# The MLP of a hybrid decoder layer, moved behind the four token blocks and multiplied by one level of Strassen

## Chip, core and metric

The kernel runs on one core of one Trainium2 chip, in one launch. The metric is the device time in microseconds (us). TensorE is called PE in the profile, VectorE DVE, ScalarE ACT, GpSimd POOL and SyncE SP. PEld is the loading of PE's stationary operand.

## What is computed

One decoder layer on 2048 prompt tokens of width 1024, and on 32 sample tokens (8 requests of 4), all in float32:

```python
def decoder_layer(x, ...):
    hn = rmsnorm(x, g_mix)
    z = hn @ w_in                                  # 1024 x 3072
    ...                                            # HGRN2 recurrence and chunked gMLP
    x = x + concatenate([o_hg, o_cm]) @ w_out      # 1024 x 1024
    s = (rmsnorm(x, g_cross) @ w_cq) @ mem_k ...   # 4 heads, 256 memory tokens, softmax
    x = x + ca @ w_co
    hm = rmsnorm(x, g_mlp) @ w_up                  # 1024 x 4096
    x = x + square(relu(hm)) @ w_down              # 4096 x 1024
    return x
y = rmsnorm(x, g_final)
```

The MLP is its last two products. Over the 2048 prompt tokens they are two thirds of the multiplications that use large weights.

## The kernel before

**Precision.** A product of float32 values is made of three products of reduced type: each operand is split into a rounded part (hi) and the rest (lo), and lo x hi, hi x lo and hi x hi are summed in PSUM. A tile of weights is 128x512, held as a pair in one of the 8 slots of `w_ring` (`RING`). One tile takes part in 12 matmuls of 128x512: 4 pieces of 128 columns by 3 parts (`gemm`, L954).

**Blocks.** The prompt is worked off in four blocks of 512 tokens, `first`, `second`, `third` and `last`. Each runs the input projection, the mixer in 8 units, the output projection, the cross attention and then its whole MLP. The MLP goes through 8 slices `e` of 512 hidden columns: `up(e+1)` (8 tiles, 96 matmuls), then `down(e)` in two halves (4 tiles, 48 matmuls each). So a block's MLP has 8 x 192 = 1536 matmuls. PSUM is two tensors of 4 banks, `half[0]` and `half[1]`, which the jobs use by turns (`block_jobs`).

**Between the products.** For each slice ACT takes the relu out of PSUM (L1769), DVE multiplies it with the PSUM value (`relu_square`, L2470), ACT rounds it to `ht_hi` (L1771), DVE subtracts to get `ht_lo` (L2473). DVE adds each half of `down` to the residual `x`, in 4 operations of 128x512 (`add_down`, L2481).

**Weights.** In the block `first` SP loads raw tiles into the 4 slots of `w_raw`, POOL splits each into the ring by two operations (`split`: L871 for hi, L874 for lo), and SP stores the pair to `w_pairs` in HBM. SP loads tile t only when tile t-4 has been split. The three later blocks load finished pairs into the ring, so that POOL has nothing to do in them:

```python
nc.gpsimd.tensor_tensor(w_hi[:, k, :], w_raw[:, s, :], zero[:].to_broadcast([P, 512]), ALU.add)
nc.gpsimd.tensor_tensor(w_lo[:, k, :], w_raw[:, s, :], w_hi[:, k, :].bitcast(F32), ALU.subtract)
```

**Sample tokens.** Their whole layer runs in 26 small steps inside the MLP slices: `sample_products` on PE at up to three points (a, b, c) of an `up` job, `sample_scalar`, `sample_vector`, and `sample_loads` on SP. A product of them (`load_product`) loads 4 MB of raw weights in two transfers of 2 MB; there are 14. The last DVE stage of `last` is `last_rows`, which ends the kernel row by row.

**Order.** Every engine's order is the order in which its function issues, and semaphores with counted events join them. The queue of SP is in order too: a load behind a wait waits.

Of the kernel before, what the change touches and what calls it, by code (L numbers as in the profile page):

```python
# [94 lines left out]
class Event:  # L95
# [27 lines left out]
def block_jobs(last):  # L123

    jobs = [(1, "zf"), (0, "zi"), (1, "zq"), (1, "kt"), (0, "zv"), (0, "zg")]
# [6 lines left out]
    jobs += [(1, ("n3", 0)), (0, ("co", 1)), (0, ("n3", 1)), (1, ("up", 0))]  # L132
    mlp = []
    for e in range(FF // 512 - 1):
        mlp += [("up", e + 1), ("dn", e, 0), ("dn", e, 1)]
    mlp += [("dn", FF // 512 - 1, 0), ("dn", FF // 512 - 1, 1)]
    for i, job in enumerate(mlp):
        if not last and job in (("dn", 6, 1), ("dn", 7, 1)):
            jobs += [(1, ("n1", job[1] - 6))]
        jobs += [(i % 2, job)]  # L140
    return jobs

# [2443 lines left out]
```

## Time and profile before

| | |
|---|---|
| median of 3 runs | 2928.12 us (2924.94 to 2928.5) |
| profiled execution, span | 2925.4 us |
| PE busy | 2885.7 us (99%), 17243 records |
| DVE busy | 1242.1 us (42%) |
| ACT busy | 643.5 us (22%) |
| POOL busy | 455.3 us (16%), nearly all of it in the first 850 us |
| moved by DMA | 675.93 MB, mean 231 GB/s |

The profiled execution has no time of its own besides its span; its span lies 2.7 us below the median of the three timed runs. Busy time is a sum over the whole span. The kernel has stages, and where POOL, DVE and the DMA queues stand against PE is to be read in each of them. A timeline row gives the start and the duration in us, the engine, the line, what is written and read, and, in brackets, how long the engine sat idle before it and for whom.

### The profile page before, as it was taken

Reading aid. Unit: us, or ns where it says so; the run is one execution under the profiler, and the core shown is the slowest. Engines: PE = TensorE matmul, PEld = TensorE weight load, DVE = VectorE, ACT = ScalarE, POOL = GpSimd, SP = SyncE. Lnnn points to the kernel's source line nnn. Section 1 sums busy time; section 2 is a strip of 40 time slices with the busy share of each in tenths; the row PEclk is TensorE's granted clock in tenths of the full one; section 3 lists DMA queues with packets and bytes.
Section 4 is the critical chain, followed back from the end, with each engine's and each line's share of the span. In section 5 each row is a group of like instructions: output and inputs, shape, how many; then the busy total and the mean of one; then the engine's idle time right before and its main releaser. Section 6 shows DMA issues by size and latency. Waiting matters only on the chain.

```text
span 2925.4 us, 40397 instructions
## 1 busy us (share of the span) xinstructions
PE 2885.7 (99%) x17243; PEld 2333.8 (80%) x17243; DVE 1242.1 (42%) x2096; ACT 643.5 (22%) x999; POOL 455.3 (16%) x362
## 2 busy tenths in 40 slices
PE   8999999999999999999999999999999999999998
PEld 7787887777888888788888888877778888877787
DVE  5578434453354633322243743222234473322233
ACT  4436222110124311011123422101012341211011
POOL 0184407888810000000000000000000000000000
PEclk9999999999999999999999999999999999999999
DMA  8895758989965456665666455566767545567654
GB/s 312 310 313 199 291 187 294 356 288 310 331 244 173 159 183 202 223 233 195 227 213 225 143 176 183 203 249 254 264 246 269 175 153 190 179 228 285 234 193 149
DMA packets 207677, 675.93 MB, mean 231 GB/s; under 512 B 22864, under 2 KB 28240, under 8 KB 207504
## 3 DMA queue, kind: packets, MB, share of 16 engines
q1 hardware_dynamic: 200480, 662.72, 64.5%
q10 hardware_dynamic: 7024, 10.68, 1.0%
q8 instruction: 136, 2.23, 0.3%
q14 instruction: 37, 0.30, 0.0%
HBM read 542.84 MB, written 130.48 MB: 230 GB/s over the span
## 4 chain that ended last, share of the span: by engine, by line
PE 90%; DVE 6%; ACT 1%; DMA 1%; SPq 1%; issue 0%; ACTq 0%; DVEq 0%
PE half L954 82%; PE half L962 2%; PE half L1283 2%; PE half L1095 1%; DVE lvl L2247 1%; DVE lvl L2260 1%; PE half L971 1%; PE half L1163 1%; PE half L1293 0%; DMA mem_raw<-in_w_ck 0%; SPq L600 0%; DMA w_pairs<-stage 0%; DVE stats L2349 0%; DVE w_ring L1935 0%; PE half L1119 0%
## 5 line engine op out<-in xcount | busy, mean ns | idle before, releaser
L954 PE MATMUL half<-a_hi,w_ring 128*128 128x512 f32 x2560 | 822.7, 397 | 0.0
L954 PE MATMUL half<-w_ring,a_hi 128*128 128x512 f32 x2176 | 676.9, 392 | 0.0
L954 PE MATMUL half<-w_ring,ht_hi 128*128 128x512 f32 x2016 | 626.6, 392 | 0.0
L954 PEld LDWEIGHTS half<-a_hi,w_ring 128*128 128x128 f32 x2560 | 480.2, 188 | 131.7 <-issue 14.3
L954 PE MATMUL half<-a_lo,w_ring 128*128 128x512 f32 x1280 | 505.4, 395 | 0.0
L954 PEld LDWEIGHTS half<-w_ring,a_hi 128*128 128x128 f32 x2176 | 409.8, 188 | 89.8
L954 PEld LDWEIGHTS half<-w_ring,ht_hi 128*128 128x128 f32 x2016 | 378.9, 188 | 82.6
L954 PE MATMUL half<-w_ring,a_lo 128*128 128x512 f32 x1088 | 433.3, 398 | 6.1 <-DVE a_lo L1848 3.6
L954 PE MATMUL half<-w_ring,ht_lo 128*128 128x512 f32 x1008 | 395.3, 392 | 0.5 <-DVE ht_lo L2473 0.5
L2481 DVE SCALAR_TENSOR_TENSOR x<-half,rstd,x 128x512 f32<-128x512 f32 x252 | 171.8, 745 | 300.5 <-PE half L954 300.5
L954 PEld LDWEIGHTS half<-a_lo,w_ring 128*128 128x128 f32 x1280 | 240.2, 188 | 56.1
L954 PEld LDWEIGHTS half<-w_ring,a_lo 128*128 128x128 f32 x1088 | 205.0, 188 | 52.7 <-issue 5.0
L871 POOL TENSOR_TENSOR w_ring<-w_raw,zero 128x512 fp32r<-128x512 f32 x165 | 187.6, 1137 | 294.6 <-PE half L971 126.2
L874 POOL TENSOR_TENSOR w_ring<-w_raw,w_ring 128x512 fp32r<-128x512 f32 x165 | 223.7, 1356 | 12.9
L954 PEld LDWEIGHTS half<-w_ring,ht_lo 128*128 128x128 f32 x1008 | 189.4, 188 | 43.6 <-DVE ht_lo L2473 0.9
L1769 ACT ACTIVATE relu<-half 128x2048 f32<-128x2048 f32 x32 | 60.3, 1883 | 660.0 <-PE half L954 653.9
L2470 DVE TENSOR_TENSOR relu<-relu,half 128x2048 f32<-128x2048 f32 x32 | 73.2, 2288 | 292.2 <-ACT relu L1769 292.2
L954 PE MATMUL half<-w_ring,b_hi 128*128 128x512 f32 x512 | 158.7, 391 | 0.0
L1469 ACT ACTIVATE a_hi<-half 128x2048 fp32r<-128x2048 f32 (+1 forms) x30 | 54.8, 1825 | 440.9 <-PE half L962 440.9
L1848 DVE TENSOR_TENSOR a_lo<-half,a_hi 128x2048 fp32r<-128x2048 f32 (+1 forms) x30 | 66.6, 2220 | 198.4 <-ACT a_hi L1469 198.4
L954 PEld LDWEIGHTS half<-w_ring,b_hi 128*128 128x128 f32 x512 | 96.2, 188 | 21.3
L2473 DVE TENSOR_TENSOR ht_lo<-relu,ht_hi 128x2048 fp32r<-128x2048 f32 x32 | 75.1, 2348 | 63.2 <-ACT ht_hi L1771 63.2
(309 smaller groups left out, 2478.5 us busy)
## 6 DMA issues: line engine op xcount, KB each, us to landing
w_ring<-w_pairs SPq DMA_DIRECT2D x704, 512.0 KB, 3.3
w_pairs<-w_ring SPq DMA_DIRECT2D x192, 512.0 KB, 5.0
w_pairs<-stage SPq DMA_DIRECT2D x16, 1024.0 KB, 5.4
w_raw<-in_w_up SPq DMA_DIRECT2D x64, 256.0 KB, 4.5
w_raw<-in_w_down SPq DMA_DIRECT2D x64, 256.0 KB, 4.0
w_s<-in_w_up SPq DMA_DIRECT2D x8, 2048.0 KB, 12.1
w_s<-in_w_down SPq DMA_DIRECT2D x8, 2048.0 KB, 11.5
w_raw<-in_w_in SPq DMA_DIRECT2D x48, 256.0 KB, 4.1
```

The costliest lines, as they stand in the source:

```text
L871: nc.gpsimd.tensor_tensor(w_hi[:, k, :], w_raw[:, s, :], zero[:].to_broadcast([P, 512]), ALU.add).then_inc(w_rounded, 1)
L874: nc.gpsimd.tensor_tensor(w_lo[:, k, :], w_raw[:, s, :], w_hi[:, k, :].bitcast(F32), ALU.subtract).then_inc(w_split.sem, 1)
L954: m = nc.tensor.matmul(ps[:, j, :], l, r, start=(i == 0 and q == 0), stop=(i == tiles_in - 1 and q == 2))
L962: m = nc.tensor.transpose(ps[:, bank0 + i // 4, (i % 4) * P:(i % 4) * P + P], t, ident[:])
L971: m = nc.tensor.matmul(out, l, r, start=(first and i == 0), stop=(last and i == 2))
L1283: m = nc.tensor.matmul(ps[rows, 0, :], src[:, k, :], w_s[k // 4][:, k % 4, c * 512:c * 512 + 512], start=(k < 2), stop=(k >= KD - 2))
L1469: nc.scalar.activation(dst, src, ACT.Copy, scale=scale).then_inc(hi_ready.sem, 1)
L1769: nc.scalar.activation(relu[:], out_of(pos, ("up", e))[:], ACT.Relu).then_inc(relu_ready.sem, 1)
L1848: ins = nc.vector.tensor_tensor(dst, src, hi.bitcast(F32), ALU.subtract)
L2470: nc.vector.tensor_tensor(relu[:], relu[:], out_of(pos, ("up", e))[:], ALU.mult).then_inc(sq_ready.sem, 1)
L2473: nc.vector.tensor_tensor(ht_lo[e % 2][:], relu[:], ht_hi[e % 2][:].bitcast(F32), ALU.subtract).then_inc(evacuated_of(pos, ("up", e)), 1)
L2481: ins = nc.vector.scalar_tensor_tensor(xc, out_of(pos, ("dn", e, c))[:, t, :], rstd[:, 24 + t:25 + t], xc, ALU.mult, ALU.add)
```

## The change

The MLP leaves the blocks. A block now ends with `co`, the output product of the attention. Its residual `x` goes to HBM (`x_rows_h`), and the transposed rows that enter the MLP go to HBM as raw float32 (`xt_h`). Behind the four blocks stand four phases, `up0`, `up1`, `down0` and `down1`, each over 1024 tokens. A phase has 4 units (`GU`), and a unit is one level of Strassen in the form with 7 products (`NQ`): it multiplies a 1024x1024 piece of weights by a 1024x1024 piece of activations, as 7 products of 512x512x512 in the place of 8. Each product has 4 tiles of weights (`KQ`) and 48 matmuls. There are 4 x 4 x 7 = 112 products, which take 5376 matmuls where the MLP had 6144.

The rest of the work goes like this:

- **Weights.** Of the 7 weight operands of a unit 3 are raw pieces and 4 are sums. POOL makes the sums in the blocks `second` to `last`, in 32 sets of 4 operations of 128x512 (L1074 to L1079), from loads of 1 MB, and SP stores them raw to `w_sums`. In the phases SP loads every tile raw (256 KB), and POOL splits all 112 x 4 = 448 tiles (L1086, L1089). Pairs are stored and loaded again only for the blocks' own weights.
- **Activations.** The four raw pieces `raws` (128x2048 each, 1 MB) of a unit are loaded on ACT's queue. DVE makes 4 sums of them in a unit (L2880). ACT rounds each of the 7 operands to hi (`operand_high`), and DVE subtracts to get lo (`operand_low`, L2907).
- **Results.** The products accumulate in PSUM along a chain where they can. In the up phases ACT copies four of seven out to `quads`, DVE adds three (`up_added`, L2925) and squares three (`up_squared`, L2932); the squares go to HBM (`ht_h`). In the down phases DVE adds all seven (`down_added`, L2946) to the residual, which is loaded into `quads`. ACT sums the squares of the final norm and scales and stores the rows.
- **Sample steps.** The same 26 steps stand in the products n = 4, 7, 11, 14, ... 91 (`SAMPLE_AT`). Of a product's 4 tiles, point a comes after the first, and b and c after the third (for four steps b comes after the second). Their loads are issued three products later, between two tiles of `w_raw`.
- **Next block.** The norm of the next block's rows (`n1`), which was made under the end of the MLP, is made under the softmax and `co`.

The core of the diff:

```diff
+def big_jobs(pos):
+    jobs = [((n + 1) % 2, ("x", n // NQ, n % NQ)) for n in range(SLOTS)]
...
+            def big_product(n):
...
+                ps = begin(pos, job)
+                pe.wait_ge(*in_big(operand_ready, n))
+                hi, lo = operand[n % 2]
...
+                for k in range(KQ):
+                    s = (t0 + k) % RING
+                    pe.wait_ge(w_split.sem, w_split.at(pos, t0 + k))
...
-            with pool.Fori(0, (W_TILES["first"] - FOLD1) // RING) as g:
+            with pool.Fori(0, len(BIG) * SLOTS * KQ // RING) as g:
                 for k in range(RING):
-                    split(g, k, FOLD0, FOLD1, after - first)
+                    s = k % RAW
+                    pool.wait_ge(w_in[s].sem, g * (16 * RING // RAW) + (w_in[s].at("up0", 0) + 16 * (k // RAW)))
+                    pool.wait_ge(w_used.sem, g * RING + (w_used.at("up0", k) - RING))
+                    nc.gpsimd.tensor_tensor(w_hi[:, k, :], w_raw[:, s, :], zero[:].to_broadcast([P, 512]),
+                                            ALU.add).then_inc(w_rounded, 1)
+                    pool.wait_ge(w_rounded, g * RING + (rounded + k + 1))
+                    nc.gpsimd.tensor_tensor(w_lo[:, k, :], w_raw[:, s, :], w_hi[:, k, :].bitcast(F32),
+                                            ALU.subtract).then_inc(w_split.sem, 1)
...
-                def relu_square(e):
-                    dve.wait_ge(relu_ready.sem, relu_ready.at(pos, e))
-                    nc.vector.tensor_tensor(relu[:], relu[:], out_of(pos, ("up", e))[:], ALU.mult
-                                            ).then_inc(sq_ready.sem, 1)
-                    dve.wait_ge(ht_hi_ready.sem, ht_hi_ready.at(pos, e))
-                    nc.vector.tensor_tensor(ht_lo[e % 2][:], relu[:], ht_hi[e % 2][:].bitcast(F32),
-                                            ALU.subtract).then_inc(evacuated_of(pos, ("up", e)), 1)
...
+            def summed(dst, a, b, op):
+                nc.vector.tensor_tensor(dst, a[:], b[:], op).then_inc(sums_ready.sem, 1)
...
+            def operand_low(n):
...
+                nc.vector.tensor_tensor(lo[:], src, hi[:].bitcast(F32), ALU.subtract).then_inc(operand_ready.sem, 1)
+            def raw_sums(n):
...
+                summed(raws[2][:], raws[0], raws[2], ALU.subtract)
+                dve.wait_ge(*sums_done(unit, 1))
+                summed(raws[0][:], raws[3], raws[2], ALU.subtract)
+            def up_added(e):
...
+                nc.vector.tensor_tensor(quads[q][:], out_of(pos, job)[:], quads[q][:], ALU.add
+                                        ).then_inc(evacuated_of(pos, job), 1)
+            def up_squared(e):
...
+                nc.vector.scalar_tensor_tensor(quads[q][:], quads[q][:], 0.0, quads[q][:], ALU.max, ALU.mult
+                                               ).then_inc(h_ready.sem, 1)
...
+            def slot(n):
...
+                if m < TOTAL:
+                    operand_sum(m)
+                if e < 2 * SLOTS:
+                    if e % NQ in (3, 4, 5):
+                        up_added(e)
+                else:
+                    down_added(e)
+                if m < TOTAL:
+                    operand_low(m)
+                    if m % NQ == 1:
+                        raw_sums(m)
+                if n in SAMPLE_AT:
+                    sample_vector(n, *SAMPLE_AT[n])
+                if e < 2 * SLOTS and e % NQ in (3, 4, 5):
+                    up_squared(e)
...
+                    for k in range(KQ):
...
+                        sp.wait_ge(w_split.sem, w_split.at(pos, t) - RAW)
+                        sp.dma_start(w_raw[:, s, :], big_tile(a, g, i, k)).then_inc(w_in[s].sem, 16)
+                        if k == 1 and a * SLOTS + n - 3 in SAMPLE_AT:
+                            key = SAMPLE_AT[a * SLOTS + n - 3]
+                            sample_loads(*key)
```

**Two places where instructions move.** The first is DVE in the MLP. Before, in the block `third`, one slice is 192 matmuls of PE, and `relu_s`, `hts` are the sample step:

```order
L2470 TENSOR_TENSOR relu<-relu,half 128x2048
L2473 TENSOR_TENSOR ht_lo<-relu,ht_hi 128x2048
L2481 SCALAR_TENSOR_TENSOR x<-half,rstd,x 128x512 x8
L2042 COPY relu_s<-half 32x512 x2
L2046 TENSOR_TENSOR relu_s<-half,relu_s 32x512 x2
L2231 SCALAR_TENSOR_TENSOR relu_s<-relu_s 32x512 x2
L1927 COPY hts<-half 128x256
```

Now, in the third unit of `up0`, the following stretch stands beside some 5 products (240 matmuls); `vm` and `s` are the sample step:

```order
L2907 TENSOR_TENSOR pair_lo<-raws,pair_hi 128x2048
L2880 TENSOR_TENSOR sum<-raws 128x2048
L2907 TENSOR_TENSOR pair_lo<-sum,pair_hi 128x2048
L2907 TENSOR_TENSOR pair_lo<-raws,pair_hi 128x2048
L2925 TENSOR_TENSOR quad<-half,quad 128x2048
L2907 TENSOR_TENSOR pair_lo<-raws,pair_hi 128x2048
L2556 TENSOR_TENSOR vm<-v_s,own 128x1024
L2564 TENSOR_TENSOR s<-half,s 128x4x128 x8
L2932 SCALAR_TENSOR_TENSOR quad<-quad 128x2048
L2925 TENSOR_TENSOR quad<-half,quad 128x2048
L2907 TENSOR_TENSOR pair_lo<-raws,pair_hi 128x2048
L2932 SCALAR_TENSOR_TENSOR quad<-quad 128x2048
```

In a slice one operation of 128x2048 read SBUF alone (`ht_lo`) and the others read `half`, which is PSUM. Now 8 of the 10 of that size read nothing but SBUF. Over the phases there are 112 of `pair_lo`, 64 of `sum` and `raws`, and 24 squares, together 200; the MLP before had 32, the `ht_lo`.

The second place is the queue of SP in the last two blocks' MLP. Before, in `third`:

```order
L611 DMA w_ring<-w_pairs 128x1024 x16
L762 DMA w_s<-in_w_co 128x4x1024 x2
L611 DMA w_ring<-w_pairs 128x1024 x16
L762 DMA w_s<-in_w_up 128x4x1024 x2
L611 DMA w_ring<-w_pairs 128x1024 x16
```

Now, in `up0`:

```order
L911 DMA w_raw<-in_w_up 128x512 x2
L922 DMA w_s<-in_w_in 128x4x1024 x2
L911 DMA w_raw<-in_w_up 128x512 x2
L911 DMA w_raw<-w_sums 128x512 x8
L911 DMA w_raw<-in_w_up 128x512 x2
L922 DMA w_s<-in_w_in 128x4x1024 x2
L911 DMA w_raw<-in_w_up 128x512 x2
```

Finished pairs went straight into the ring with 8 slots. Now every tile of the MLP, in all four phases, goes through the 4 slots of `w_raw` and through POOL.

## Rows read from the trace of the kernel before

**Rows 1.** The page: busy time by engine, and the chain that ended last.

```profile
PE 2885.7 (99%) x17243; PEld 2333.8 (80%) x17243; DVE 1242.1 (42%) x2096; ACT 643.5 (22%) x999; POOL 455.3 (16%) x362
...
PE 90%; DVE 6%; ACT 1%; DMA 1%; SPq 1%; issue 0%; ACTq 0%; DVEq 0%
```

**Rows 2.** The chain in order of time (start, us, what): one MLP slice without sample work.

```profile
2672.71 44.59 PE half L954 x192
```

**Rows 3.** Timeline, PE: each block's last transposes before its MLP, and its MLP's end.

```profile
459.75 0.60 PE L962 MATMUL half<-ident,xg 128*128 128x128 f32 x4
...
833.73 0.62 PE L954 MATMUL half<-w_ring,ht_hi 128*128 128x512 f32 x2
...
1148.12 1.91 PE L962 MATMUL half<-ident,xg 128*128 128x128 f32 x16
...
1535.83 0.62 PE L954 MATMUL half<-w_ring,ht_hi 128*128 128x512 f32 x2
...
1850.20 1.91 PE L962 MATMUL half<-ident,xg 128*128 128x128 f32 x16
...
2230.90 0.62 PE L954 MATMUL half<-w_ring,ht_hi 128*128 128x512 f32 x2
...
2544.92 1.91 PE L962 MATMUL half<-ident,xg 128*128 128x128 f32 x16
...
2915.74 0.62 PE L1233 MATMUL half<-w_ring,ht_hi 128*128 128x512 f32 x2
```

**Rows 4.** Timeline, POOL in the block first: one tile, and the start of the next.

```profile
434.10 1.04 POOL L871 TENSOR_TENSOR w_ring<-w_raw,zero 128x512 fp32r<-128x512 f32 x1 [88.42 <-DMA w_raw<-in_w_up]
435.22 1.29 POOL L874 TENSOR_TENSOR w_ring<-w_raw,w_ring 128x512 fp32r<-128x512 f32 x1
436.47 1.04 POOL L871 TENSOR_TENSOR w_ring<-w_raw,zero 128x512 fp32r<-128x512 f32 x1
```

**Rows 5.** Timeline, POOL: five operations that ran beside `ht_lo`, and one that did not.

```profile
453.09 1.04 POOL L871 TENSOR_TENSOR w_ring<-w_raw,zero 128x512 fp32r<-128x512 f32 x1 [0.33 <-PE half L954]
...
484.38 3.09 POOL L871 TENSOR_TENSOR w_ring<-w_raw,zero 128x512 fp32r<-128x512 f32 x1
...
610.79 3.22 POOL L874 TENSOR_TENSOR w_ring<-w_raw,w_ring 128x512 fp32r<-128x512 f32 x1
...
657.17 3.10 POOL L871 TENSOR_TENSOR w_ring<-w_raw,zero 128x512 fp32r<-128x512 f32 x1
...
703.82 3.23 POOL L874 TENSOR_TENSOR w_ring<-w_raw,w_ring 128x512 fp32r<-128x512 f32 x1
...
792.81 3.15 POOL L871 TENSOR_TENSOR w_ring<-w_raw,zero 128x512 fp32r<-128x512 f32 x1
```

**Rows 6.** Timeline, DVE, in the same stretch.

```profile
453.05 2.29 DVE L2406 TENSOR_TENSOR x<-half,x 128x2048 f32<-128x2048 f32 x1 [4.04 <-PE half L954]
...
483.44 3.13 DVE L2473 TENSOR_TENSOR ht_lo<-relu,ht_hi 128x2048 fp32r<-128x2048 f32 x1 [1.98 <-ACT ht_hi L1771]
```

**Rows 7.** Timeline, POOL: its waits for a raw tile behind sample loads.

```profile
562.18 1.04 POOL L871 TENSOR_TENSOR w_ring<-w_raw,zero 128x512 fp32r<-128x512 f32 x1 [6.42 <-DMA w_raw<-in_w_up]
...
607.29 1.04 POOL L871 TENSOR_TENSOR w_ring<-w_raw,zero 128x512 fp32r<-128x512 f32 x1 [2.59 <-DMA w_raw<-in_w_up]
...
752.19 1.04 POOL L871 TENSOR_TENSOR w_ring<-w_raw,zero 128x512 fp32r<-128x512 f32 x1 [7.53 <-DMA w_raw<-in_w_up]
```

**Rows 8.** The page: ACT's relu, 32 times.

```profile
L1769 ACT ACTIVATE relu<-half 128x2048 f32<-128x2048 f32 x32 | 60.3, 1883 | 660.0 <-PE half L954 653.9
```

**Rows 9.** PE near the start: timeline, then a stretch (length, PE, PEld, DVE, ACT, POOL, clock, DMA).

```profile
14.74 0.77 PE L954 MATMUL half<-w_ring,a_lo 128*128 128x512 f32 x1 [3.57 <-DVE a_lo L1848]
15.30 1.05 PE L954 MATMUL half<-w_ring,a_hi 128*128 128x512 f32 x2
16.16 0.63 PE L954 MATMUL half<-w_ring,a_lo 128*128 128x512 f32 x1
...
10.00:20.00 10.00, 6.41 (x26) 5.12 (x26) 8.34 (x10) 6.02 (x7) 0.00 (x0) 0.83 1.08 346
```

More of the change, by code:

```diff
@@ L120, in next, with block_jobs @@
         return self.n
[L123 to L125 removed]
+def block_jobs(pos):
+    norm3 = [(0, ("n3", c)) for c in range(2)] if pos != "first" else []
+    jobs = [(1, "zf")] + norm3 + [(0, "zi"), (1, "zq"), (1, "kt"), (0, "zv"), (0, "zg")]
     for u in range(UNITS):
@@ L257, in program @@
         b4 = sb("b4", [NS, H])
+        with ExitStack() as z:
+            raws = [sb(f"raws{i}", [P, KQ, BT], F32, z) for i in range(4)]
         a_hi = sb("a_hi", [P, KD, BT], F32R)
@@ new lines, in program @@
+        w_used = event("w_used", prime=RING, **jobs.per(2))
+        pe_done = event("pe_done", **jobs.per(3))
+        evacuated = [event(f"evacuated{h}", prime=1, **jobs.per(h)) for h in range(2)]
+        x_in = event("x_in", block=TT, step=16)
+        nx_in = [event(f"nx_in{i}", mem=2, block=2, last=0, step=16) for i in range(2)]
+        gain_in = event("gain_in", mem=["n1"], block=["n2", "n3"], down0=["y"], step=16)
+        mixers = ["ln", "oa", "ob"]
+        norms = {"mem": ["nm", "n1a", "n1b"], **{b: ["n2", "n1a", "n1b", "n3"] for b in BLOCKS}, "last": ["n2", "n3"],
+                 "down1": ["yb0", "yb1"]}
@@ new lines, in program @@
+        ssq_ready = event("ssq_ready", **norms)
+        all_norms = {**norms, **{b: mixers + norms[b] for b in BLOCKS}, "down0": ["ya", "yb"], "down1": ["ya", "yb0", "yb1"]}
+        var_ready = event("var_ready", **all_norms)
+        rstd0_ready = event("rstd0_ready", **all_norms)
+        n1_rows = [("n1", t) for t in range(TT)]
+        halves = {n: [(n, c) for c in range(2)] for n in ("n2", "n3")}
+        xn_ready = event("xn_ready", mem=[("nm", t) for t in range(MT)] + n1_rows,
+                         block=halves["n2"] + n1_rows + halves["n3"], last=halves["n2"] + halves["n3"])
@@ new lines, in program @@
+        y_squares, y_gained = event("y_squares", down0=4, down1=3), event("y_gained", down0=4, down1=3)
+        y_rstd = event("y_rstd", down0=2, down1=3)
+        y_left = sem("y_left")
+        y_out = [event(f"y_out{i}", step=16, down0=1, down1=4 if i % 2 else 1) for i in range(4)]
+        y_rows = sem("y_rows")
+        rows_done, x_rows, r3_ready = sem("rows_done"), sem("x_rows"), event("r3_ready", block=1)
+        x_ready = [event(f"x_ready{i}", down0=1, down1=0 if i == 3 else 1) for i in range(4)]
```

1021 lines of the change are left out of this document (678 added, 343 removed).

## Prediction

> **What bounds the kernel now.** I read the page first: PE is busy for 2885.7 of 2925.4 us, and the chain that ended last runs for 90% of the span through PE, 6% through DVE [rows 1]. So a matmul that goes is time that goes, as long as nothing else takes PE's place. Then the price of a matmul: a slice of the MLP without sample work is 192 matmuls in 44.59 us, 0.2322 us each [rows 2], hence 12 x 0.2322 = 2.79 us for one tile of weights and 48 x 0.2322 = 11.1 us for one of the new products. Last I looked at the engines that the change loads, in the one stage that already works as the new phases will: the block `first`, where POOL splits raw tiles while PE multiplies them. Undisturbed, a tile takes POOL 436.47 - 434.10 = 2.37 us [rows 4]. That is 85% of PE's 2.79 us. The share of 16% that the page gives POOL hides this, since three blocks of four need nothing from it.
>
> The rows that decide are those on POOL and DVE together. POOL's two operations last 1.04 and 1.29 us alone [rows 4], and 1.04 us also while DVE adds a PSUM tensor to an SBUF tensor (the first row of each group) [rows 5, 6]. While DVE makes `ht_lo`, whose two inputs both lie in SBUF, they last 3.09, 3.22, 3.10, 3.23 and 3.15 us [rows 5]: longer by 2.05, 1.93, 2.06, 1.94 and 2.11, mean **2.02 us**. DVE also waits for POOL: it took 3.13 us [rows 6] where the added operation of the same size took 2.29. Before, there is one such encounter in 16 tiles: 16 x 2.37 + 2.0 = 39.9 us against 44.6 us of PE. It costs nothing.
>
> **What the change removes.** From the last transposes before a block's MLP to the MLP's last matmul it is 374.0, 386.4, 379.4 and 369.5 us (834.35 - 460.35, 1536.45 - 1150.03, 2231.52 - 1852.11, 2916.36 - 2546.83) [rows 3], together 1509.4. Two tiles of `up` lie ahead of these transposes in each block, 4 x 2 x 2.79 = 22.3. All of it leaves the blocks: 1531.7 us, of which 6144 x 0.2322 = 1426.6 are the MLP's matmuls, 6 x 1.91 = 11.5 the transposes of the next block's rows (which stay, under `co`), and the remaining 94 us are the sample steps. Outside the MLP there stay 2925.4 - 1531.7 + 11.5 = 1405.2 us.
>
> **What it adds outside the phases.** (a) At the three seams the rows of `n3` are transposed inside `zf`. The second set must wait until ACT has copied the first out, and ACT stands behind the statistics and the scaling of `x`. Counting the steps by operations of 2.29 us on DVE [rows 6] and 1.9 us on ACT [rows 8] it is about 2 us late each time, 6 us, with 4 more at the entry to `up0`: 10 us. (b) POOL's 128 operations for the sums of weights meet DVE in the mixers, where DVE is 6% of the chain. Bounds: 0, and 128 x 1.3 = 166 us if each held DVE for its whole length and PE with it. Half of them fall outside the mixers, most of the rest where DVE has slack: I take 7 us. (c) The end: before, the span ended 2925.4 - 2916.4 = 9 us behind the last matmul. Now ACT has, beside the last product, 4 squares, 8 scalings and the transfer of the left and upper rows ahead of its last rows; by the same counting it ends about 14 us later. Sum outside: 1405.2 + 10 + 7 + 14 = **1436 us**. The extra traffic to HBM (the residual, the raw rows, the squares, 1 MB each) I cost at nothing: it replaces the pair stores and loads of 512 KB per tile, and POOL's cover is priced below.
>
> **The phases, by PE.** 5376 x 0.2322 = 1248 us, and 94 us of sample steps. The steps get tighter: where a sample step stands in a unit's first product, DVE reaches it only behind a sum, an operand and two more sums, 5 operations or some 12 to 14 us, longer than the 11.1 us of the product. I put 50 us of such waits for the 26 steps. By PE: 1392 us.
>
> **The phases, by POOL.** Pure splitting is 448 x 2.37 = 1062 us. DVE has 200 operations of 128x2048 that read SBUF alone (112 operands, 64 sums, 24 squares); at 2.02 us each they hold POOL for 404 us. The sample steps and the final gain add small ones, 32 us. The Trainium skill would make it more: "SBUF - State Buffer", section "SBUF: two separate sides", says that the pair of ports which the two engines share is locked by one of them for its whole instruction. By that rule each costs the full 2.29 us, 458 us, and the time would be 54 us above mine; the five rows stand 0.2 to 0.4 us below it, and the measurement decides. The rule speaks against this change in kind, and the rows do too.
>
> Then the raw tiles. A sample product loads 4 MB between two tiles, and POOL waited 6.4 and 7.5 us behind such loads, 2.6 behind one of 2 MB [rows 7]. The four raw slots now last longer, since a tile takes POOL (1062 + 404 + 32) / 448 = 3.34 us and not 2.37: 4 x 0.97 = 3.9 us more cover. So 7.0 - 3.9 = 3.1 us for each of the 13 products left in the phases, 40 us, and nothing for the 2 MB loads. Sum: 1062 + 404 + 32 + 40 = 1538. POOL starts 8 tiles ahead (-19), and behind its last tile PE has a whole product (+11): 1530. **POOL, not PE, is the longer one by 138 us.** The two are near each other in the units with sample steps, and a ring of 8 tiles doesn't hide every coincidence; bounds 0 and 50, I take 17. Phases: 1547 us.
>
> **Sum.** 1436 + 1547 = 2983 us of span, 58 us above the profiled 2925.4. The median of the runs lies 2.7 us above that span: **2986 us**. PE is spared 178 us of matmuls, and all of it and more is given to POOL's queue.
>
> DVE is not the bound: per unit of the up phases 14 operations at 2.3 to 3.1 us and 3 additions are 39 to 50 us of some 95. ACT has less. Nor is the change of norms at the seam between `down0` and `down1`: ACT is held there for perhaps 25 us by stores and loads of `quads`, but POOL fills its 8 slots meanwhile and PE catches up at 2.79 us a tile against 3.34.
>
> **Rivals.**
> - *PE stays the bound (faster).* Most of DVE's operations would fall into POOL's pauses or wait themselves for it. For: POOL has 15% of pauses in `first`. Against: a bound engine has none, and in each of the five encounters with POOL at work it was POOL that lost the 2 us. Then 1436 + 1392 = 2828, with the median's offset 2831 us. The point where it turns: the phases must come under 1489 us to beat the old time, which is (1489 - 17 + 8 - 1062 - 32 - 40) / 200 = 1.73 us lost per encounter in place of 2.02.
> - *The clock falls (slower still).* After a wait of 3.57 us near the start the next matmuls come 0.43 us apart ((16.16 - 15.30) / 2), and the granted clock of that stretch is 0.83 [rows 9]: the level of 1.2 GHz. PE will now sit idle for up to 4 us when two DVE operations fall into one tile. At a mean clock of 0.85 the 1392 us of PE become 1638, above POOL's 1547: 3074, or 3077 us. Against it: such waits are short and the work between them long. "TensorE: Matmul & The Clock Gate" of the Trainium skill, section "HAM oscillation - how this bites in real kernels", describes that very pattern, tiles of work with waits between them, each beginning at the low clock; no stage of this trace shows it repeated.
> - *Raw tiles come late.* The extra cover is eaten by the loads of `raws` and stores of squares on the other queue: 13 x 7.0 + 8 x 2.6 = 112 in place of 40, +72 us, 3058 us.
> - *The change doesn't do what it says.* The order shows 768 matmuls fewer of 128x512 and 200 such DVE operations; I give this no chance.
>
> **Chances.** Forecast 0.63, PE-bound 0.17, clock 0.10, late tiles 0.10. The forecast's own range is 2930 to 3045 (outside work 0 to 50 us more or less, 1.9 to 2.3 us per encounter, loads 0 to 80). Leaving out most of the PE-bound case and the top of the clock case gives 2905 to 3085 for 8 in 10. A measurement of this kernel tells 0.2%, about 6 us, from no change. Faster by more: the PE-bound case and the lowest end of the forecast, 0.19. Same: 0.04. Slower: 0.77.
>
> **What would show it.** In the profile after, PE should fall from 99% to about 91% busy, with its waits in the phases put down to POOL's `w_ring`; POOL should be busy nearly all of the last 1540 us, with means near 1.9 us in place of 1.14 and 1.36; each unit of 7 products should take about 95 us in the up phases and 89 in the down phases (28 x 2.37 plus 14 or 11 x 2.02), a few more with sample loads, not 78. The blocks should show 315 us as before. I am wrong if a unit takes under 88 us, if the waits of PE name DVE or ACT, or if the clock in the phases is below 0.95.

## The result, and the profile after

The changed kernel takes **3008.9 us** (median of 4 runs, 3006.4 to 3010.2) against 2927.7 us: ratio 1.0273, 95% interval 1.0259 to 1.0288. It is 81 us slower, inside the predicted range and 23 us above the predicted 2986. The profiled execution has a span of 3008.4 us.

The page of the changed kernel, busy time by engine and the chain that ended last, answers to [rows 1]:

```profile
PE 2802.7 (93%) x16475; PEld 2228.5 (74%) x16475; DVE 1679.2 (56%) x2050; ACT 845.2 (28%) x1155; POOL 1723.0 (57%) x1130
...
PE 60%; DVE 12%; POOL 10%; issue 10%; DMA 4%; ACT 2%; SPq 1%; ACTq 0%; POOLq 0%; DVEq 0%
```

PE has 768 matmuls fewer and 83 us less busy time, and still the span is 83 us longer: PE went from 99% to 93% busy. Its share of the chain fell from 90% to 60%, and what took its place is spread over DVE, POOL, DMA and stretches without a releaser. That spread is the first sign that more than one thing is wrong. The waits of PE (engine, line, releaser: us in all, times, longest) say it more plainly:

```profile
PE half L1435 <- issue: 35.5, 6, 12.0
PE half L1435 <- POOL w_ring L1089: 24.6, 13, 9.2
PE half L1502 <- issue: 18.4, 2, 9.5
PE half L1537 <- DVE dec_s L2497: 17.7, 1, 17.7
PE half L1492 <- DVE quad L2946: 12.7, 4, 6.4
PE half L1180 <- DVE relu_s L2617: 10.0, 3, 5.6
PE half L1462 <- POOL w_ring L1089: 8.4, 1, 8.4
PE half L1604 <- DVE s_all L2592: 7.3, 1, 7.3
```

Before, the longest wait of PE for an operand of the MLP was 0.5 us. Here POOL's `w_ring` has 33 us (24.6 + 8.4); the lines 1502, 1537, 1492, 1180 and 1604 are products and transposes of the sample steps. `issue` stands where the profile shows no releaser, 54 us in eight waits. By DVE's timeline four of the six of L1435 (29 us) end as DVE finishes an operand (`pair_lo`), and the two of L1502 as it has copied the transposed keys of a sample step, behind two sums of `raws`. All gaps of PE over 0.25 us between the last matmul of the blocks (1411.5) and the last one of the kernel (2999.7) sum to 166 us.

POOL's two operations on the MLP's tiles (us in all, mean ns, idle before and its releasers), and four stretches (length, busy PE, PEld, DVE, ACT, POOL, granted clock, DMA share, GB/s):

```profile
L1089 POOL TENSOR_TENSOR w_ring<-w_raw,w_ring 128x512 fp32r<-128x512 f32 x448 | 736.7, 1644 | 35.2
L1086 POOL TENSOR_TENSOR w_ring<-w_raw,zero 128x512 fp32r<-128x512 f32 x448 | 696.0, 1554 | 248.8 <-DMA w_raw<-in_w_up 165.7 <-PE half L1435 53.5 <-DMA w_raw<-in_w_down 29.3
```

```profile
1420.70:2999.70 1579.00, 1422.22 (x6455) 1091.75 (x6455) 894.96 (x516) 361.87 (x311) 1411.95 (x894) 0.94 0.57 196
...
1500.00:1600.00 100.00, 82.26 (x405) 61.06 (x404) 63.77 (x55) 29.52 (x23) 80.86 (x51) 0.91 0.66 235
...
1900.00:2000.00 100.00, 90.53 (x449) 72.10 (x448) 49.09 (x22) 27.54 (x18) 96.28 (x62) 0.95 0.61 205
...
2800.00:2900.00 100.00, 97.69 (x412) 76.74 (x411) 50.93 (x21) 15.32 (x8) 97.49 (x65) 1.00 0.42 135
```

There are **two regimes**. At 2800 there are no sample steps: POOL is busy for 97.5% of the time, PE has small gaps, the clock is 1.00. At 1500 neither engine is full, 82% and 81%, at a clock of 0.91. From POOL's timeline a unit of seven products (28 tiles, from the start of one low part to that of the 28th behind it) lasts 87.5, 105.2, 109.0, 103.1, 102.0, 93.5, 104.5, 102.2 us in the up phases and 92.2, 95.8, 97.2, 96.5, 107.2, 90.1, 90.6, 89.5 us in the down phases. The last three hold no sample products. PE's own work is 78 us a unit, and 7 more with its share of the sample products.

What I had predicted of POOL beside DVE is there to be read. First POOL, then DVE, without sample steps:

```profile
2819.88 1.04 POOL L1086 TENSOR_TENSOR w_ring<-w_raw,zero 128x512 fp32r<-128x512 f32 x1
2821.00 3.43 POOL L1089 TENSOR_TENSOR w_ring<-w_raw,w_ring 128x512 fp32r<-128x512 f32 x1
2824.39 3.09 POOL L1086 TENSOR_TENSOR w_ring<-w_raw,zero 128x512 fp32r<-128x512 f32 x1
2827.55 3.23 POOL L1089 TENSOR_TENSOR w_ring<-w_raw,w_ring 128x512 fp32r<-128x512 f32 x1
2830.74 1.04 POOL L1086 TENSOR_TENSOR w_ring<-w_raw,zero 128x512 fp32r<-128x512 f32 x1
2831.86 3.32 POOL L1089 TENSOR_TENSOR w_ring<-w_raw,w_ring 128x512 fp32r<-128x512 f32 x1
```

```profile
2818.79 2.29 DVE L2946 TENSOR_TENSOR quad<-half,quad 128x2048 f32<-128x2048 f32 x1
2821.00 2.28 DVE L2907 TENSOR_TENSOR pair_lo<-sum,pair_hi 128x2048 fp32r<-128x2048 f32 x1
2823.31 6.31 DVE L2880 TENSOR_TENSOR raws<-raws 128x2048 f32<-128x2048 f32 x2
2829.55 2.28 DVE L2946 TENSOR_TENSOR quad<-half,quad 128x2048 f32<-128x2048 f32 x1
2831.75 2.28 DVE L2907 TENSOR_TENSOR pair_lo<-raws,pair_hi 128x2048 fp32r<-128x2048 f32 x1
```

The two operands and the two sums of `raws` meet four of POOL's operations, which last 3.09 to 3.43 us. The additions that read PSUM meet two, which keep their 1.04 us.

### The profile page after: what moved, and what is told of

Same layout as the page of the kernel before. It is cut to its first block, busy times and chain, and to the rows that moved or that the text cites. A ratio compares the mean times of both kernels' runs of the same rounds, so it can differ in the third digit from the quotient of the medians.

```text
span 3008.4 us, 40808 instructions
## 1 busy us (share of the span) xinstructions
PE 2802.7 (93%) x16475; PEld 2228.5 (74%) x16475; DVE 1679.2 (56%) x2050; ACT 845.2 (28%) x1155; POOL 1723.0 (57%) x1130
## 3 DMA queue, kind: packets, MB, share of 16 engines
q10 hardware_dynamic: 29200, 132.33, 11.7%
## 4 chain that ended last, share of the span: by engine, by line
PE 60%; DVE 12%; POOL 10%; issue 10%; DMA 4%; ACT 2%; SPq 1%; ACTq 0%; POOLq 0%; DVEq 0%
PE half L1146 33%; PE half L1435 20%; POOL w_ring L1086 9%; PE half L1154 2%; DMA w_raw<-in_w_up 2%; POOL w_ring L1089 2%; DVE raws L2880 1%; DVE lvl L2633 1%; PE half L1288 1%; PE half L1492 1%; DVE lvl L2646 1%; DMA w_raw<-in_w_down 1%; DVE pair_lo L2907 1%; PE half L1163 1%; PE half L1363 1%
## 5 line engine op out<-in xcount | busy, mean ns | idle before, releaser
L1086 POOL TENSOR_TENSOR w_ring<-w_raw,zero 128x512 fp32r<-128x512 f32 x448 | 696.0, 1554 | 248.8 <-DMA w_raw<-in_w_up 165.7
L1089 POOL TENSOR_TENSOR w_ring<-w_raw,w_ring 128x512 fp32r<-128x512 f32 x448 | 736.7, 1644 | 35.2
L1435 PE MATMUL half<-pair_hi,w_ring 128*128 128x512 f32 x1792 | 587.3, 406 | 39.9 <-issue 24.2
L1435 PE MATMUL half<-w_ring,pair_hi 128*128 128x512 f32 x1760 | 566.7, 404 | 0.0
L1074 POOL TENSOR_TENSOR w_comb<-w_in_raw 128x512 f32<-128x512 f32 x32 | 43.0, 1342 | 771.2 <-DMA w_in_raw<-in_w_up 417.9
L1146 PEld LDWEIGHTS half<-w_ring,a_hi 128*128 128x128 f32 x2176 | 410.8, 189 | 97.5
L1435 PEld LDWEIGHTS half<-pair_hi,w_ring 128*128 128x128 f32 x1792 | 346.7, 193 | 136.6 <-issue 42.9
L1435 PEld LDWEIGHTS half<-w_ring,pair_hi 128*128 128x128 f32 x1760 | 340.3, 193 | 82.0
L1435 PE MATMUL half<-w_ring,pair_lo 128*128 128x512 f32 x880 | 360.3, 409 | 31.2 <-POOL w_ring L1089 14.0
L1435 PE MATMUL half<-pair_lo,w_ring 128*128 128x512 f32 x896 | 361.7, 404 | 0.0
L2907 DVE TENSOR_TENSOR pair_lo<-raws,pair_hi 128x2048 fp32r<-128x2048 f32 x80 | 208.9, 2611 | 128.4 <-ACT pair_hi L2031 127.7
L2946 DVE TENSOR_TENSOR quad<-half,quad 128x2048 f32<-128x2048 f32 x55 | 126.0, 2291 | 199.6 <-PE half L1435 185.3
L1435 PEld LDWEIGHTS half<-w_ring,pair_lo 128*128 128x128 f32 x880 | 170.3, 193 | 88.3 <-POOL w_ring L1089 23.5
L1435 PEld LDWEIGHTS half<-pair_lo,w_ring 128*128 128x128 f32 x896 | 173.3, 193 | 40.4
L2880 DVE TENSOR_TENSOR sum<-raws 128x2048 f32<-128x2048 f32 x32 | 85.5, 2671 | 151.4 <-PE half L1435 146.7
L1146 PE MATMUL half<-a_hi,w_ring 128*128 128x512 f32 x512 | 163.3, 395 | 0.0
L2907 DVE TENSOR_TENSOR pair_lo<-sum,pair_hi 128x2048 fp32r<-128x2048 f32 x32 | 84.6, 2643 | 71.4 <-ACT pair_hi L2031 71.4
```

The costliest lines, as they stand in the source:

```text
L1074: nc.gpsimd.tensor_tensor(t[:, 0, :], w[:, 1, :], w[:, 0, :], ALU.subtract)
L1146: m = nc.tensor.matmul(ps[:, j, :], l, r, start=(i == 0 and q == 0), stop=(i == tiles_in - 1 and q == 2))
L1435: m = nc.tensor.matmul(ps[:, j, :], l, r, start=(i in FRESH and k == 0 and q == 0), stop=(k == KQ - 1 and q == 2), skip_group_check=i not ...
L2880: nc.vector.tensor_tensor(dst, a[:], b[:], op).then_inc(sums_ready.sem, 1)
L2907: nc.vector.tensor_tensor(lo[:], src, hi[:].bitcast(F32), ALU.subtract).then_inc(operand_ready.sem, 1)
L2946: nc.vector.tensor_tensor(quads[q][:], out_of(pos, job)[:], quads[q][:], ALU.add).then_inc(evacuated_of(pos, job), 1)
```

## The experiments

My theory at first: DVE's operations on SBUF alone hold POOL, and nothing else matters much. Its rivals: the sample steps' handshakes pace most units, and the granted clock.

### e1: ACT makes the high parts

```
-  nc.gpsimd.tensor_tensor(w_hi[:, k, :], w_raw[:, s, :], zero..., ALU.add).then_inc(w_rounded, 1)
+  pool.wait_ge(big_hi, g * RING + (k + 1))
+  nc.scalar.copy(w_hi[:, t % RING, :], w_raw[:, t % RAW, :]).then_inc(big_hi, 1)
```

ACT's copies stand at the end of its slot n, for the tiles of product n + 2.

> ACT makes the hi part of the MLP's weight tiles (448 copies of 128x512), POOL keeps only the lo part. Theory (POOL's two operations per tile, held up by DVE, bound the phases): POOL loses 448 x 1.55 us of its queue, falls well below PE, and PE bounds: 1411 us before the phases, 1248 of matmuls, 94 of sample steps, 50 to 90 of their waits, 9 of tail, so 2815 to 2860 us, below the kernel before. Rival (the sample steps and the chain of operands set the pace, POOL only looks full): under 40 us gained, 2970 to 3010. Rival (the clock): the granted clock stays near 0.95 and PE's matmuls don't get closer, 2900 to 2950.

Measured: 2988.6 us, ratio 1.0201 (1.0186 to 1.0217). Only 20 us came back, the rival's number. The row of POOL, and two stretches:

```profile
L1084 POOL TENSOR_TENSOR w_ring<-w_raw,w_ring 128x512 fp32r<-128x512 f32 x448 | 761.4, 1716 | 903.4 <-ACT w_ring L2024 903.0
```

```profile
1500.00:1600.00 100.00, 82.84 (x385) 59.97 (x384) 45.64 (x51) 41.69 (x47) 41.97 (x27) 0.90 0.64 233
...
2750.00:2890.00 140.00, 140.00 (x599) 112.39 (x598) 72.27 (x31) 55.73 (x66) 97.40 (x55) 1.00 0.51 162
```

POOL lost half of its work (761 us in place of 1433). In the units without sample steps PE is now busy without a gap. In the stretch with them that is shown nothing has changed: 83% busy, clock 0.90. So POOL's hold is real there where I could see it undisturbed, and hardly counts in the thirteen units that carry the steps' products.

### e2 and e3: half the elements, from SBUF and from PSUM

```
e2  -  nc.vector.tensor_tensor(lo[:], src, hi[:]..., ALU.subtract)
    +  nc.vector.tensor_tensor(lo[:, 0:u], src[:, 0:u], hi[:, 0:u]..., ALU.subtract)
e3  -  nc.vector.tensor_tensor(quads[q][:], out_of(pos, job)[:], quads[q][:], ALU.add)
    +  nc.vector.tensor_tensor(quads[q][:, 0:2], out_of(pos, job)[:, 0:2], quads[q][:, 0:2], ALU.add)
```

In e2 `u` is 2 in place of 4 for 131 operations on SBUF (operands, sums and squares); e3 halves the 79 additions that read PSUM.

> 131 of DVE's 200 operations of 128x2048 that read SBUF alone are cut to half their length (operands from raw pieces after the first unit, the sums that stay in raws, the squares); those parts of the MLP are left uncomputed. Theory: each holds POOL for about 1.0 us less, 131 us less in all, 2870 to 2900 us, with PE still waiting for POOL in the long run. Rival (DVE's own time sets the pace): DVE is spared 131 x 1.15 = 150 us, and the time falls by about the same, so this run alone doesn't part them; the next does.

> The 79 additions of DVE that read one input from PSUM (24 in the up phases, 55 in the down phases) are cut to half their length; half of each result is left out. DVE is spared 79 x 1.1 = 87 us. Theory: they never held POOL, so at most 15 us is gained, 2990 to 3010. Rival (DVE's own time or its latency sets the pace): 50 to 90 us gained, 2920 to 2960.

Measured: e2 2941.5 us, ratio 1.0044 (1.0029 to 1.0059), 67 us less than the changed kernel, and 41 above the top of its expected range; e3 3002.8 us, ratio 1.0251 (1.0235 to 1.0267), 6 us less. POOL's rows of e2 and then of e3:

```profile
L1089 POOL TENSOR_TENSOR w_ring<-w_raw,w_ring 128x512 fp32r<-128x512 f32 x448 | 679.9, 1518 | 35.1
L1086 POOL TENSOR_TENSOR w_ring<-w_raw,zero 128x512 fp32r<-128x512 f32 x448 | 605.7, 1352 | 322.0 <-DMA w_raw<-in_w_up 179.0 <-PE half L1435 112.6 <-DMA w_raw<-in_w_down 26.1
```

```profile
L1089 POOL TENSOR_TENSOR w_ring<-w_raw,w_ring 128x512 fp32r<-128x512 f32 x448 | 729.7, 1629 | 35.1
L1086 POOL TENSOR_TENSOR w_ring<-w_raw,zero 128x512 fp32r<-128x512 f32 x448 | 704.9, 1573 | 244.9 <-DMA w_raw<-in_w_up 159.2 <-PE half L1435 49.1 <-DMA w_raw<-in_w_down 36.0
```

It is the operands' place that counts: operations on SBUF alone, halved, gave POOL 147 us; 79 from PSUM, halved, gave it nothing (POOL's busy time rose by 2). But e2 regained 67 us where e1, which spared POOL far more, regained 20. What e2 has besides is a DVE with some 131 x 1.15 = 150 us less to do, which also reaches the sample steps earlier; what of the 67 us is due to which, no run separates.

### e4 and e5: the sample loads among the raw tiles

```
e4  -  load_product("zqf")
    +  if a == 0 and n == 2 and k == 0:  load_product("zqf")
e5  +  n = 4 if name in ("zqf", "zig", "wo", "co") else 1
```

Before e4 the load stood ahead of the first raw tile; now it stands behind the ninth, the first of product 2. In e5 ten sample products load a quarter of their weights.

> The 4 MB of the first sample product are loaded behind the ninth raw tile of the phases, not ahead of the first. Theory: PE waited 9.2 us at the entry and POOL started no tile ahead; both go, and since POOL bounds the phases its head start of up to 8 tiles counts too: 9 to 28 us gained, 2981 to 3000. Rival (the later load only moves POOL's wait by two products): 0 to 5 us gained.

> Of 10 of the sample products only a quarter of the raw weights is loaded (1 MB in place of 4 MB each); the sample tokens' results are wrong, the instructions are the same. Theory (POOL is the bound and each wait of it for a raw tile counts): POOL waited 64 us for raw tiles inside the phases, about half of it behind these loads, so 15 to 40 us gained, 2970 to 2995. Rival (the loads are covered by the four slots): under 5 us.

Measured: e4 2994.6 us, ratio 1.0228 (1.0214 to 1.0242), so 14 us less than the changed kernel; e5 3005.2 us, ratio 1.0264 (1.0247 to 1.028), 4 us less. e4 confirms an error of mine. POOL's first tile and PE's first product of the phases in the changed kernel:

```profile
1416.13 3.08 POOL L1086 TENSOR_TENSOR w_ring<-w_raw,zero 128x512 fp32r<-128x512 f32 x1 [131.13 <-DMA w_raw<-in_w_up]
```

```profile
1420.70 0.77 PE L1435 MATMUL half<-pair_hi,w_ring 128*128 128x512 f32 x1 [9.24 <-POOL w_ring L1089]
```

The first raw tile stands on SP's queue behind a load of 4 MB, so POOL has no head start at all. e5, where the rival's number came, says that the other ten loads cost little while POOL is slow.

### e6: e1 and e4 together

> The hi parts on ACT and the late load together. If PE is the bound once ACT has the hi parts, the entry's 9 us go and the head start is worth nothing more: 5 to 12 us below the run with the hi parts on ACT alone. If POOL were still the bound, 15 to 28 us below it.

Measured: 2984.2 us, ratio 1.0189 (1.0175 to 1.0203), 4 us under e1. The gaps of PE in the phases still sum to 144 us. With POOL out of the way and the start mended, 56 us are missing to the kernel before. The theory of one bound had fallen.

### e7, e8, e9: without the sample steps

```
e7  -  SAMPLE_AT = dict(zip((n for n in range(4, TOTAL) if n % NQ in (0, 4)), SAMPLE_STEPS))
    +  SAMPLE_AT = {}
e8     e7 with the edit of e1
e9     the kernel before, its four functions for the sample steps empty
```

> The changed kernel without the 26 sample steps (their products, evacuations and loads; the sample outputs are not computed, the prompt's path is complete). Theory, two regimes: the thirteen units that carry sample steps take 92 to 109 us because of the steps' handshakes and the lower granted clock, the three without are bound by POOL at 88 to 91. Without steps all sixteen units take about 91 us: 1421 us outside the phases + 16 x 91 = 2877 us, range 2860 to 2900; granted clock 0.98 or more in the phases; PE's waits all put down to POOL's w_ring. Rival: POOL's hold paces all units and the sample steps lie in its shadow, as I predicted: not below 2950 us.

> The changed kernel without the sample steps, and with ACT making the high parts of the 448 weight tiles, so that POOL has one operation per tile. Theory: nothing but PE bounds a unit, 78 us each: 1421 + 16 x 78.5 = 2677 us, range 2665 to 2715, clock 0.98 or more. Rival: something else than POOL and the sample steps also holds the units (ACT's own waits, DMA of the raw tiles): above 2740 us.

> The kernel before without its 26 sample steps, as the yardstick for the two runs above. PE is the bound there, so the 94 us of sample products and up to 50 us of waits beside them go: 2928 - 94 = 2834 down to 2784 us. With the theory of two regimes the changed kernel stays about 60 to 90 us behind it also without sample steps (POOL's hold), and is 100 us or more ahead of it once ACT makes the high parts.

Measured: e7 2908.8 us, ratio to the whole kernel before 0.9937 (0.9915 to 0.9959); e8 2730.5, 0.9325 (0.9309 to 0.934); e9 2833.0, 0.968 (0.9664 to 0.9696). A stretch of e7 in the up phases, the first wait of PE in e7's list, and three stretches of e8:

```profile
1500.00:2400.00 900.00, 798.14 (x3254) 610.95 (x3253) 439.18 (x169) 198.49 (x105) 878.86 (x542) 0.98 0.51 164
```

```profile
PE half L1434 <- POOL w_ring L1088: 125.5, 105, 3.4
```

```profile
1500.00:2300.00 800.00, 800.00 (x3426) 643.43 (x3425) 432.28 (x178) 366.05 (x394) 501.27 (x286) 1.00 0.59 193
2300.00:2460.00 160.00, 136.11 (x564) 108.66 (x563) 89.56 (x47) 72.50 (x111) 93.31 (x48) 0.93 0.55 176
2460.00:2700.00 240.00, 240.00 (x1027) 192.91 (x1026) 129.81 (x55) 95.39 (x120) 156.94 (x84) 1.00 0.42 128
```

e7 is the pure case of the forecast: POOL busy for 879 of 900 us, PE waiting 105 times for it. Its units last 94.2 us in the up phases (seven of eight within 0.1) and 88.7 to 89.0 in undisturbed down units; the prediction had 95 and 89. My expectation for this run took 91 for both and came out 32 us low; the top of its range lies 9 us under the measured time. Per operation of DVE that is (94.2 - 28 x 2.37) / 14 = 1.99 us and (88.9 - 66.4) / 11 = 2.05 us.

e8 takes the hold away: 178 us less, PE full for 800 us on end. It missed its range by 16 us, mostly at one place, between the down phases, where PE waited 12.1 and 11.7 us and the granted clock of those 160 us is 0.93. In e7 the same seam cost PE 19 us of waiting, but the two units around it were together only 6 us longer than two others: POOL had worked on.

The sample steps cost 2928 - 2833 = 95 us in the kernel before, their pure product time of 94. In the changed kernel they cost 3009 - 2909 = 100 us, although POOL left PE 11 to 16 us of slack in each unit; beside a fast POOL 2984.2 - 2730.5 = 254 us. So they are paced by their own waits. And without them the changed kernel is 76 us behind the one before (POOL's hold) and 102 ahead of it once the hold is gone (e8).

### e10: the steps at products 4 and 6

```
e6, and
-  n % NQ in (0, 4)
+  n % NQ in (4, 6)
```

> ACT makes the high parts and the first sample load goes behind the first raw tiles (as in the run at 2984 us), and the sample steps stand at products 4 and 6 of a unit instead of 0 and 4. At product 0 DVE has 9.2 us of operand sums before it comes to the sample step, of a slot of 11 us; at product 6 it has 2.3 to 4.7. Theory: the gaps of PE come from the steps at product 0, and fall by 40 to 90 us with what the clock gives back: 2895 to 2945 us. Rival: the handshakes of a step are as long wherever it stands: within 10 us of 2984.

Measured: 2956.0 us, ratio 1.0093 (1.0076 to 1.011), 28 us under e6; less than the 40 to 90 of the theory, well over the rival's 10. Why DVE is late at product 0 shows in the changed kernel; PE had begun this product at about 1524:

```profile
1524.13 2.29 DVE L2880 TENSOR_TENSOR sum<-raws 128x2048 f32<-128x2048 f32 x1 [4.63 <-DMA raws<-xt_h]
1530.30 2.90 DVE L2907 TENSOR_TENSOR pair_lo<-sum,pair_hi 128x2048 fp32r<-128x2048 f32 x1 [3.88 <-ACT pair_hi L2031]
1533.23 6.28 DVE L2880 TENSOR_TENSOR raws<-raws 128x2048 f32<-128x2048 f32 x2
1539.43 3.38 DVE L2478 TENSOR_TENSOR bb_s<-bb_s 128x32 f32<-128x32 f32 x3
```

```profile
1553.82 0.31 PE L1537 MATMUL half<-qq_s,kk_s 128*32 128x32 f32 x2 [17.74 <-DVE dec_s L2497]
```

DVE reaches the step at 1539.4, 15 us into a product of 11, works on it for 14 us, and PE stands for 17.7. What was left in e10 has two more causes. First ACT in e10, behind a sample load on SP's queue and then at the seam (the start of `down1`), and PE there:

```profile
1562.04 1.26 ACT L2025 CAST w_ring<-w_raw 128x512 fp32r<-128x512 f32 x2 [13.77 <-DMA w_raw<-w_sums]
...
2606.16 2.87 ACTq L2100 DMA_DIRECT2D quad<-x_rows_h  x2
2609.40 1.90 ACT L2039 CAST pair_hi<-sum 128x2048 fp32r<-128x2048 f32 x1 [8.57 <-DMA out<-quad]
```

```profile
2613.72 0.77 PE L1431 MATMUL half<-w_ring,pair_lo 128*128 128x512 f32 x1 [14.81 <-issue]
```

ACT waits for the stored rows ahead of an operand that needs nothing from them. And DMA issues of e10 (KB each, median us to landing): the sample load, issued at 1543.5, two raw tiles ahead of it (1541.80 to 1543.30) and two behind it (1544.50 to 1545.70):

```profile
w_s<-in_w_in SPq DMA_DIRECT2D x2, 2048.0 KB, 15.0
...
w_raw<-w_sums SPq DMA_DIRECT2D x2, 256.0 KB, 3.6
...
w_raw<-w_sums SPq DMA_DIRECT2D x2, 256.0 KB, 17.2
```

A raw tile ahead of the 4 MB lands in 3.6 us, one behind them in 17.2; the median over the whole of e7, which has no such loads, is 3.2. Two single waits of PE for the sample weights themselves, 10.0 and 8.7 us, are left besides.

### e11 and e12: the places mended, with and without ACT's part

```
   SP, raw tiles of the phases:
-  sample_loads(*key)
   ...
   ACT, slot(n):
-  x_loaded(3, q)
   ...
   operand_high(m)
+  x_loaded(3, q)
   sample_scalar(n, *SAMPLE_AT[n])
+  sample_loads(*key)
+  if n == 1:  load_product("zqf")
   ...
-  n % NQ in (0, 4)
+  n % NQ in (4, 6) and n not in (6, 13, 34)
```

So the sample loads go to ACT's queue, the seam's wait for the rows goes behind the operand, and the steps get other products. e11 has e1's edit besides; in e12 POOL makes both parts.

> On the run at 2956 us (ACT makes the high parts, steps at products 4 and 6), three more changes of place: the weights, keys and values of the sample steps are issued on ACT's queue once the step before has used its buffer, and no longer stand in SP's queue between the raw weight tiles (ACT waited 13.8 and 16.8 us for a raw tile behind them); three steps that need a 4 MB load get two thirds of a unit more (PE waited 10.0 and 8.7 us for w_s); and at the seam of the two down phases ACT makes the operand before it waits for the stored rows (PE waited 14.8 and 12.6 us there, granted clock 0.86). Theory: most of the 133 us of PE's gaps goes, 2870 to 2920 us, under the kernel before; PE's work alone would be 2731 + 94 = 2825. Rival: only the seam's 15 to 30 us come back and the handshakes stay: 2925 to 2945.

> The same places as in the run beside it (steps at 4 and 6, sample loads on ACT's queue, the seam, the first load late), but POOL splits the weights alone as in the changed kernel. Theory: POOL bounds the units (94 us in the up phases, 89 in the down phases, as without sample steps) and the sample products lie in PE's slack of 11 to 16 us per unit: 2909 - 20 (seam) + 0 to 50 = 2889 to 2940 us. Rival: the changed kernel's 100 us for the sample steps are not a matter of their place: 2980 us or more.

Measured: e11 **2891.0 us**, ratio 0.9867 (0.985 to 0.9883); e12 2931.6 us, ratio 1.0009 (0.9999 to 1.0018). The page of e11, its phases in one row, and its longest waits of PE:

```profile
PE 2766.6 (96%) x16475; PEld 2207.6 (76%) x16475; DVE 1601.6 (55%) x2050; ACT 1102.5 (38%) x1604; POOL 1103.5 (38%) x682
```

```profile
1420.00:2880.00 1460.00, 1378.30 (x6406) 1064.53 (x6404) 815.77 (x512) 611.93 (x752) 794.72 (x444) 0.97 0.62 214
```

```profile
PE half L1424 <- issue: 40.6, 15, 6.8
PE half L1593 <- DVE s_all L2668: 12.4, 1, 12.4
```

PE's gaps are 74 us, from 166; the clock of the phases is 0.97, from 0.94. e11 is 37 us (1.3%) faster than the kernel before, which no other version here with sample steps is. Of e11's gains over e10 the runs don't separate the three moves; in the trace the seam's two waits went from 14.8 and 12.6 us to 6.8 and 6.8.

The medians side by side (us):

| sample steps | POOL makes both parts | ACT makes the high part |
|---|---|---|
| as the change places them | 3008.9 | 2988.6 (e1) |
| placed anew | 2931.6 (e12) | 2891.0 (e11) |
| left out | 2908.8 (e7) | 2730.5 (e8) |

Read down, the new places are worth 77 us beside a slow POOL and 98 beside a fast one. Of the 77 the late first load has 14 (e4); of the 98 it has 4 (e6), the products 4 and 6 for the steps 28 (e10), and the three moves of e11 together 65. Read across, relieving POOL is worth 20, 41 and 178 us. Against the row without steps, placed anew they still cost 23 us beside a slow POOL and 160 beside a fast one, for 94 us of products. Both are rather low, since e7 and e8 still have the seam as the change made it; how much of the 160 another placing would save was not tried. Two bounds lie close together, and each hides the other; neither edit alone tells what it is worth.

## Why the prediction was right, and where not

The sign, the range and one mechanism were right; the account of the phases was half right, and the time came so near because errors of both signs met. From the last matmul of the blocks to the end, against POOL's chain of the trace:

| term | predicted, us | measured, us |
|---|---|---|
| ahead of the phases | 1413 | 1411.5 |
| POOL's start against PE's (head start) | -19 | +4.6 |
| pure splitting | 1062 | 1062 |
| held by DVE (predicted 404 + 32; measured 1432.7 busy, less 448 x 2.33) | 436 | 389 |
| POOL waiting for raw tiles (predicted: behind sample loads) | 40 | 64 |
| POOL waiting for PE | 17 | 53.5 |
| behind POOL's last tile | 11 | 14.3 |
| end (9 + 14) | 23 | 8.7 |

- **Removed and added outside.** Right: 1411.5 against 1405.2 - 9 + 10 + 7 = 1413.2. The end was mis-sized: 14 us more than before were predicted for ACT's tail, none came (8.7 us, before 9).
- **POOL held.** Right in mechanism and size: 1.99 and 2.05 us per encounter in e7 against 2.02. The Trainium skill, "SBUF - State Buffer", section "SBUF: two separate sides", has the lock last the whole instruction; with 2.29 us the units of e7 would be 98.4 and 91.6 us, the trace shows 94.2 and 88.9. Where it counts an operation with two inputs in SBUF among those that take the lock, the trace agrees: e3's additions, with one input in PSUM, held nothing. In the changed kernel the hold is smaller, 389 us: POOL's operations that lasted over 1 us more than alone are 187, at 2.00 us each, against 206 at 2.01 in e7, so it is their number that fell, not their price. DVE met POOL idle more often there: beside 17 of its 199 recorded operations POOL paused for over 1 us, in e7 beside none.
- **Head start.** Wrong: the raw tiles were to be ahead by 8, but the load of `zqf` stands before them on the queue. I had the rows for its price [rows 7] and not the order.
- **"By PE: 1392 us", with 50 us of waits.** This is the step that failed. With POOL out of the way (e6) the phases still take 1554 us. PE's gaps there are 144 us; 32 us of gaps remain in e8, without any step, so some 112 are the steps', not 50. The clock took its part, and the sum had put it at nothing: of its busy time in the phases PE spends 96 us at the level of 1.2 GHz in e6 and 14 in e8. The text had named the cause (DVE reaches the step 12 to 14 us into a product of 11) and then priced it at 2 us a step; the run shows 17.7 us for a single one. In the changed kernel the 1588 us from the blocks' last matmul on are 1342 of work at full clock (1248 + 94), 166 of gaps and 80 of longer busy time. The 166 are not all the steps': one of 12.0 us, at 1460.7, is an operand that DVE makes behind the last block's rows, and e7 has one of 9.3 us at the same place.
- **"POOL, not PE, is the longer one by 138 us."** So not true as written: the two lie within some 20 us of each other, and that is why the edit to POOL alone gave 20 us (e1).
- **The seam between the down phases** at nothing: right where POOL is the bound (6 us for 19 us of waits in e7), wrong as soon as PE is (e8).
- **The rivals.** That PE stays the bound gave 2831 us; PE did become nearly the bound, at a much higher price than that. The clock fell, to 0.94 in the phases, not to 0.85. "TensorE: Matmul & The Clock Gate" of the Trainium skill, section "HAM oscillation - how this bites in real kernels", has tiles of work with waits between them, each beginning at the low clock. The trace agrees: the stretches shown with waits of several us have 0.91 to 0.95, e8 has 0.93 around two waits and 1.00 before and behind.
- **Its own tests.** Units over 88 us: yes, with one exception of 87.5. But two of the three signs of being wrong occurred: PE's waits name DVE more than POOL, and the clock is below 0.95. PE is 93% busy and not 91; POOL is busy for 89% of the phases; its means are 1.55 and 1.64 us, where "near 1.9" did not even fit my own sum, (1062 + 404 + 32) / 896 = 1.67.

## What to carry to other kernels

When a change shortens the pieces of work between which small dependent steps are threaded, price each step by when its engine is free within the shorter piece, not by its work: here a step that cost nothing beside 22 us of products cost up to 18 us beside 11. When two engines come within a few per cent of each other, take both bounds away together before judging either; the two edits gave 20 and 77 us alone and 118 together. And check what stands ahead of the first tile on each queue.

## What I had not expected of the hardware

- A wait of PE costs more than its length, through the clock, but less than the mean clock of the stretch suggests. e8's 160 us with the waits of 12.1 and 11.7 us have a mean of 0.93, which reads like 11 us lost. But the lower level fell mostly on the waits themselves. The two stretches of e8 at that level (length, busy PE, PEld, DVE, ACT, POOL, granted clock, DMA share, GB/s), and the sum over all 24 such stretches of the changed kernel's phases:

```profile
2385.53:2399.18 13.65, 5.25 (x12) 4.13 (x13) 7.57 (x3) 6.82 (x13) 7.08 (x3) 0.50 0.68 236
2412.84:2423.08 10.24, 3.56 (x9) 2.81 (x10) 5.92 (x3) 4.27 (x6) 5.39 (x2) 0.50 0.75 254
...
sum 180.92, PE 117.59 PEld 87.80 DVE 109.17 ACT 32.65 POOL 146.41; mean PE 4.90 PEld 3.66 DVE 4.55 ACT 1.36 POOL 6.10
```

In e8 PE was busy for 8.8 us at this level, at 0.44 us a matmul (5.25 / 12) in place of 0.23: 4.4 us lost for 24 us of waits. In the changed kernel it was busy for 117.6 us at it, which is at most 59 of the 80 us of longer busy time; the other 21 stay open. No run here held the clock fixed.

- POOL and DVE share the loss unevenly, and both lose. POOL's operation goes from 1.04 to 3.09 us. DVE's sometimes keeps its 2.28 us (2821.00 above) and sometimes takes 2.9 (1530.30): its operations on SBUF alone last 2.75 us on the mean over the phases, 93 us in all above 2.28 each, where POOL loses 389.
- A small transfer behind a large one on the same queue waits for it (17.2 us to landing against 3.6 ahead of it). Raw tiles issued while sample weights were on their way landed after 10.1 us (median of 48, longest 24.2) in the changed kernel, and after 7.2 (76, longest 8.6) in e12, where the weights stand on ACT's queue; the median of all others is 3.1 us in both. In e10 and e11 it is 13.0 and 7.3 us, and ACT's waits for raw tiles fell from 201 us (112.5 + 55.7 + 33.2) to 138 (64.5 + 55.9 + 17.7). The steps' places differ between these runs too, so the queue's share in the gain of time is not separated.
